# One wait fewer on the SyncE queue ahead of expert 3's gate and up weights

## The diff under test

SyncE no longer waits for the gather of expert 2's rows (semaphore `xg_in[0]`) before it sends the two loads of expert 3's gate and up weights. It still waits for the four stores of the normalized rows, because slot 3 lies in the tile `h2` that they read. Nothing else differs.

```diff
             sp.wait_ge(h2_out, 16 * NT)
-            sp.wait_ge(xg_in[0], 16)
             expert_w13(3, 3)
             sp.wait_ge(w13_lo, KC)
             expert_w13(4, 0)
```

## The computation

```python
g_logits = xt @ w_group + b_group
_, g_idx = lax.top_k(g_logits, 1)
e_sel = ...                                # the 4 expert logits of the chosen group
top_v, top_i = lax.top_k(e_sel, 2)
top_w = softmax(top_v) * g_w
for gi in range(4):                        # 4 groups of 4 experts
    hg = silu(einsum('td,edf->tef', xt, w1[gi])) * einsum('td,edf->tef', xt, w3[gi])
    hg = hg * combine[:, gi, :, None]
    y = y + einsum('tef,efd->td', hg, w2[gi])
return rms_norm(x + y, final_g)
```

## Baseline

| | |
|---|---|
| median of 3 runs | 786.75 us (782.29 to 787.61) |
| the profiled execution's own time | 785.07 us |
| its span | 783.4 us |
| TensorE matmul busy | 691.6 us (88%) |
| VectorE busy | 475.5 us (61%) |
| ScalarE busy | 351.0 us (45%) |
| GpSimd busy | 302.5 us (39%) |
| read from HBM | 103.96 MB |
| mean granted TensorE clock | 0.962 |

### Profiler output for the unedited kernel

One profiled execution on the slowest core, in us unless ns is written; L12 is line 12 of the kernel. 1 busy time (PEld: TensorE's weight loads), 2 busy tenths in 40 slices (PEclk: granted clock), 3 DMA queues, 4 the chain that ended last, 5 costly groups with the idle time before them and its releaser, 6 DMA issues.

```text
span 783.4 us, 10567 instructions
## 1 busy us (share of the span) xinstructions
PE 691.6 (88%) x3642; PEld 506.1 (65%) x3642; DVE 475.5 (61%) x800; ACT 351.0 (45%) x524; POOL 302.5 (39%) x407
## 2 busy tenths in 40 slices
PE   2999499988899999979999999999899899989940
PEld 2877377776676768857877777455686566666610
DVE  4799744875665658775642246112678477776618
ACT  5337468654666552114324431112255455565403
POOL 2495716442777778854600200000252232322100
PEclk9899799999999999989999999999899999999985
DMA  7331131202110222333243793310629999999336
GB/s 239 89 104 55 54 82 28 56 28 82 54 54 28 81 67 69 81 95 95 58 105 97 219 338 133 107 54 27 196 60 333 339 337 323 325 333 339 142 118 256
DMA packets 113682, 111.21 MB, mean 142 GB/s; under 512 B 15651, under 2 KB 101823, under 8 KB 113576
## 3 DMA queue, kind: packets, MB, share of 16 engines
q1 hardware_dynamic: 106944, 100.15, 40.5%
q0 software_dynamic: 6144, 9.95, 3.9%
q10 hardware_dynamic: 552, 0.56, 0.2%
HBM read 103.96 MB, written 12.66 MB: 149 GB/s over the span
## 4 chain that ended last, share of the span: by engine, by line
PE 46%; DVE 15%; issue 11%; POOL 10%; SPq 8%; DMA 6%; ACT 2%; POOLq 1%; DVEq 0%
PE big L847 7%; PE big L1107 7%; PE big L849 7%; PE big L848 7%; SPq L603 5%; POOL X L729 4%; DMA r<-in_moe_w 4%; SPq L607 3%; PE big L1194 3%; POOL X L725 3%; PE tp L828 3%; PE big L1042 2%; DVE w13l L2057 2%; PE tp L1133 1%; PE sc L1173 1%
## 5 line engine op out<-in xcount | busy, mean ns | idle before, releaser
L847 PE MATMUL big<-hnh,wh 128*128 128x512 f32 x336 | 136.3, 406 | 11.8 <-ACT r L1331 10.4
L848 PE MATMUL big<-hnl,wh 128*128 128x512 f32 x336 | 133.0, 396 | 0.0
L849 PE MATMUL big<-hnh,wl 128*128 128x512 f32 x336 | 132.9, 395 | 0.0
L492 DVE TENSOR_TENSOR wl<-wraw,wh 128x1024 fp32r<-128x1024 f32 x52 | 69.1, 1331 | 45.0 <-ACT wh L1272 43.6
L1272 ACT ACTIVATE wh<-wraw 128x1024 fp32r<-128x1024 f32 x58 | 60.6, 1052 | 57.3 <-PE big L849 30.8
L847 PEld LDWEIGHTS big<-hnh,wh 128*128 128x128 f32 x336 | 64.4, 192 | 33.6 <-issue 16.9
L849 PEld LDWEIGHTS big<-hnh,wl 128*128 128x128 f32 x336 | 64.2, 191 | 14.1
L848 PEld LDWEIGHTS big<-hnl,wh 128*128 128x128 f32 x336 | 64.4, 192 | 12.6
L1194 PE MATMUL big<-r,late 128*128 128x512 f32 x128 | 59.8, 611 | 9.6 <-DMA r<-in_moe_w 8.3
L1107 PE MATMUL big<-r,mix 128*128 128x512 f32 x128 | 57.8, 597 | 1.8 <-DVE mix L1805 1.5
L1171 PE MATMUL sc<-w13h,xgTh 128*128 128x512 f32 x128 | 51.5, 402 | 0.5 <-DVE xgTl L2085 0.4
(11 more groups left out here) (333 smaller groups left out, 1463.4 us busy)
## 6 DMA issues: line engine op xcount, KB each, us to landing
r<-in_moe_w SPq DMA_DIRECT2D x32, 1024.0 KB, 13.9
wraw<-in_w_in SPq DMA_DIRECT2D x38, 512.0 KB, 3.7
act<-in_moe_w SPq DMA_DIRECT2D x8, 1024.0 KB, 11.4
h<-in_moe_w SPq DMA_DIRECT2D x8, 1024.0 KB, 11.2
wraw<-in_w_branch SPq DMA_DIRECT2D x8, 512.0 KB, 3.6
r<-in_w_out SPq DMA_DIRECT2D x8, 512.0 KB, 8.3
r<-in_x SPq DMA_DIRECT2D x4, 512.0 KB, 6.2
wraw<-in_w_in SPq DMA_DIRECT2D x8, 256.0 KB, 3.4
```

The costliest lines, as they stand in the source:

```text
L492: tensor_tensor(wl[:, m % 2, :], wraw[:, m % WR, :], wh[:, m % 2, :].bitcast(f32), SUB).then_inc(lo_done(m)[0], 1)
L847: mmul(bank[:, :], w[0][:, k, :], rhs[0][:, k, :], start=(k == 0), stop=False)
L848: mmul(bank[:, :], w[0][:, k, :], rhs[1][:, k, :], start=False, stop=False)
L849: ins = mmul(bank[:, :], w[1][:, k, :], rhs[0][:, k, :], start=False, stop=(k == ks - 1))
```

## A guess before measuring

Transfers were taken to set the pace in the long stretch of loads and for later experts. TensorE's stand and slow clock, 3.5 + 1.9 = 5.4 us, counted as 4.5, took 786.75 to 782.2 us, range 777.5 to 786.5.

## On the chip

Faster: a run takes 1.1% less time than it did.

The changed kernel takes 776.4 us (median of 4 runs, 775.29 to 777.64) against 786.91 us for the kernel before (median of 4, 782.29 to 787.61). The ratio is 0.9887, 95% interval 0.9856 to 0.9917: 1.1% faster, about 8.9 us by the ratio (6.5 to 11.3 by the interval; the two medians alone lie 10.5 us apart). The span of the profiled execution is 774.4 us where it was 783.4.

What follows compares the result with a forecast made beforehand.

Steps and rivals of the forecast that it cites:

- The queue is idle and the loads can leave about 10 us earlier: SyncE queue, between its last store and 587.18: expert 3's two 1 MB loads can leave near 577, about 10 us earlier.
- The load for expert 4 follows at 588.22: SyncE queue in the kernel before: expert 4's load is sent at 588.22, after expert 3's gate and up weights at 587.18.
- The load for expert 5 still waits for a split, so a part of the lead turns into idle transfers: Later loads: expert 5's waits for the split of expert 1's weights, idling transfers; 4.5 us of 5.4 us counted.
- The stand of 3.5 us at expert 2's down projection goes, and 1.9 us of slower clock behind it: 5.4 us: TensorE, late down weights of expert 2: the 3.5 us stand and 1.9 us in the next eight matmuls go, 5.4 us.
- Not all of the 5.4 us reach the end; 4.5 do: Path to the end: expert 5's wait and later experts limited by transfers leave 4.5 us of the 5.4.
- A delay of the gather is free up to a few us: Expert 2's gathered rows: transposes start some 5 us after the gather landed, so a delay of a few us costs nothing.

## Review

### Why the prediction was half right

It forecast 782.2 us, with 777.5 to 786.5 as the range; the kernel takes 776.4 (786.9 before), 1.1 us under the range. Measured by the ratio from the 786.75 us that the forecast began with, it is 777.9 us, just inside its lower end. Faster by over 1% had been given a chance of 0.15, and 1.1% came (0.8 to 1.4). The direction held, and so did the mechanism, earlier bytes that save TensorE's waits; the size did not: a gain of 4.5 us was forecast, and the ratio of 0.9887 is 8.9 us.

The main cause of the measured outcome is this. In the kernel before the loads of expert weights set the pace from 588 to 725 us, at 341 GB/s from 600 to 640 and a DMA share of about 1, and the 10 us ahead of that stretch stood almost idle (7 GB/s from 580 to 585). The change moves 2.5 MB into the idle time, and nearly all of that lead of 7.4 us comes back as waits (stands) that TensorE no longer has: 8.3 us of waits for down weights became 1.6. That it is the supply of weights was shown by taking 17% of the weight traffic away: then the kernel took 776.6 us without the change and 777.2 with it.

- **The queue is idle and the loads can leave about 10 us earlier.** Right: 577.23 for 587.18.
- **The load for expert 4 follows at 588.22.** The prediction counts only expert 3's loads as leaving earlier. Expert 4's was only queued behind the wait; its condition had been met at 583.2, and it left at 583.25. Much of the gain hangs on it: with expert 3's load early and expert 4's held back until the gather had landed (592.07, later than in the kernel before), the gain was 3.4 us instead of 8.9. How much of the difference comes from leaving 3.9 us later than in the kernel before was not separated.
- **The load for expert 5 still waits for a split, so a part of the lead turns into idle transfers.** Wrong for the stretch that it names. The load does wait, and leaves at 590.52, but expert 4's bytes are still flowing then: 341 GB/s and a share of 1.10 from 585 to 595.
- **The stand of 3.5 us at expert 2's down projection goes, and 1.9 us of slower clock behind it: 5.4 us.** Right in size: the stand went, and the step behind it, from one expert's group to the next, fell from 11.8 to 10.0 us. That is 1.8 us and not 1.9: the 3.44 us that the prediction compares with is a piece of the chain, which leaves out a beginning that the timeline has (3.60 us for the eight). The granted clock, a mean of 0.81 from 615 to 620 and 0.85 from 620 to 625 before, so in part at the lower of its levels, 1.2 GHz, was 1.00 (2.4 GHz) in the changed kernel. The Trainium skill (TensorE: Matmul & The Clock Gate, What's actually happening) tells of two clock levels, half and full, that follow TensorE's recent activity; the trace agrees, with a clock of 1.00 from 616 to 618, where TensorE was busy for 0.23 us of the two, and of 0.53 from 618 to 620, as it worked again.
- **Not all of the 5.4 us reach the end; 4.5 do.** This is the step that failed. It counted one stand and discounted it, where five more followed, 4.8 us in all, at experts 6 to 12. They were in the trace of the kernel before: the waits over the whole stage come to 8.3 us in 6 pieces, but the row that the prediction counts ends at 625. It took the limit by transfers further on as a reason to lose a part of the gain; it is the reason why more is gained, as a lead of the whole stream is paid out at every later stand, not only at the first. The sum that the traces give is 3.5 + 1.8 at the first stand, 3.2 at the later ones (4.8 less the 1.6 that remain), about 1.0 in small gaps beside them, less 0.6 for the late gather: 8.9 us. That the first stand is no cost of its own was shown by sending expert 2's down weights ahead of expert 5's gate and up weights in the kernel before: the stand vanished there, came back as 4.5 us one expert later, and the time did not change (ratio 1.0013, 0.9992 to 1.0035).
- **A delay of the gather is free up to a few us.** Nearly. GpSimd issued it 4.2 us later, and TensorE's transposes started 1.1 us later; at the next expert 0.6 us of it was left. The slack of some 5 us was used up because the gather itself also took longer beside the loads (issued 586.63, landed 593.7, about 7 us, where it had been about 4.6). The Trainium skill (DMA: Bandwidth & Descriptors, Issuing engines are not separate DMA queues) says that transfers of SyncE and GpSimd run on the same 16 DMA engines and interleave; the wait for lists of 1 KB agrees, which rose from 1.8 to 6.0 us beside SyncE's 2 MB.

The dose fits as well: with expert 3's load held only until the lists of slots had landed, 582.38, halfway, the waits for weights fell by 4.8 us to 3.5 and the kernel gained 6.8 us.

### What to carry to other kernels

Where a long stretch is paced by transfers and the stretch ahead of it leaves the DMA engines idle, value an earlier load by the bytes it moves into the idle time, and cap it by the sum of all waits for those transfers up to the end, not by the first one; here the lead was 7.4 us and 6.7 us of waits went, with 1.8 us of slow matmuls behind the longest of them on top. When a wait at the head of an in-order queue is removed, look up when each of the next loads' own conditions were met; they move too. Reordering loads within a full queue moves a stand from one place to the next, and only more bytes moved earlier, or fewer bytes, takes it away.

### What the runs showed of the hardware

Small transfers suffered more than larger ones beside the loads: reading lists of 1 KB each held GpSimd for 6.0 us beside 2 MB of weights in flight, and 1.8 us without, while the first gather took 7.1 us for about 4.6. In the two runs in which TensorE stood 3.5 us or more at a down projection the next eight matmuls were slow (5.37 us after 3.5 us in the kernel before, 5.15 us after 4.5 us with expert 2's down weights sent first, 3.6 otherwise), while after stands of 0.2 to 2.3 us they were not (3.67 us).
